# Sample rows as stacked halves, Newton roots for the attention tails, and four gate projections moved later

## What was changed

1. The sample's rows (jobs `r == PT` of v, q, k, gv, mq and the two of O) are made from stacked halves: `h_lo` of the sample lies beside `h_hi` in 64 added columns, so that one stationary tile of 128 columns holds both, and 16 matmuls take the place of 24. The low half comes out in rows 64 to 127 of the bank; ScalarE copies it to SBUF, VectorE adds it to rows 0 to 63, and only then the job's own readers run. Sample jobs change places with neighbours in gv (second last), mq (second) and the second half of O (second last).
2. The eight tails of the prompt's attention lose ScalarE's four square roots. VectorE makes a first guess by integer operations (3 instructions, `tail_guess`), GpSimdE three Newton steps (12 instructions on 128x4, each waiting for the one before), and VectorE's reciprocal falls away.
3. The gate projections 20 to 23 go from the units 20 to 23 to the steps 32 and 33 and to the start of the sample, where two S jobs stood; all 15 S jobs now lie in the loop over the sequences, two in each of the first seven.
4. `page_transposes(0)` goes from between the steps 32 and 33 to behind step 33. On the queue of SyncE `load_slot(9)` goes behind the first two pages of values, the table `comb` and `page_keys(2)`; the table is loaded there and not at the start.
5. The transposes and the copy of the last k rows go behind the first gate projection. `ring_high_of(PA0)` goes ahead of the last `norm_evict` of Q.

```diff
-    add("V", [("rows", "gv", r) for r in range(PT + 1)])
+    add("V", [("rows", "gv", r) for r in (*range(PT - 1), PT, PT - 1)])
-    add("Q", [("rows", "mq", r) for r in range(PT + 1)])
+    add("Q", [("rows", "mq", r) for r in (0, PT, *range(1, PT))])
-    add("O", [("out", r, j) for j in range(2) for r in range(PT + 1)])
+    add("O", [("out", r, 0) for r in range(PT + 1)] + [("out", r, 1) for r in (*range(PT - 1), PT, PT - 1)])
-FILL_A = [1] * 24 + [0] * 10
+FILL_A = [1] * 20 + [0] * 12 + [1, 1]
-FILL_S = [2 if b < 5 else 1 for b in range(NB)]
+FILL_S = [2] * 7 + [1]
...
+            def tail_newton(k):          # GpSimdE
+                x, y, a = ostat[:, 0, :], ostat[:, 2, :], ohalf[:, :]
+                pool.wait_ge(guessed, k + 1)
+                for i in range(3):
+                    settle(pool.tensor_tensor(out=a, in0=y, in1=y, op=ALU.mult))
+                    settle(pool.tensor_tensor(out=a, in0=a, in1=x, op=ALU.mult))
+                    settle(pool.tensor_scalar(a, a, -0.5, 1.5, ALU.mult, ALU.add))
+                    end = pool.tensor_tensor(out=y, in0=y, in1=a, op=ALU.mult)
+                    if i < 2:
+                        settle(end)
+                end.then_inc(oroot_done, 1)
+            for k in range(PT - 1):
+                tail_newton(k)
             pool.wait_ge(sc_read, 2 * NU)
...
                 pool.wait_ge(new_keys, x + 1)
+            tail_newton(PT - 1)
...
             page_keys(0)                 # SyncE
-            load_slot(9)
...
             page_values(1)
+            sp.wait_ge(pv_done, NU)
+            sp.dma_start(comb, tab["comb"]).then_inc(comb_in, 16)
+            page_keys(2)
+            load_slot(9)
             sp.wait_ge(new_keys, 2)
...
-            page_keys(2)
             page_keys(3)
...
+            def sample_product(n, kind, bank):   # TensorE
+                w_hi, w_lo, _ = W4[kind]
+                for k in range(KD):
+                    both = h_hi[:, k, NP_TOK:T + NS_TOK]
+                    nc.tensor.matmul(bank[:, :], both, w_hi[:, k, :], start=(k == 0), stop=False)
+                    end = nc.tensor.matmul(bank[:, :], both, w_lo[:, k, :], start=False, stop=(k == KD - 1))
+                end.then_inc(hv_full[n % 2], 1)
...
                 if u < NU:
                     scores(u)
-                if u == 0:
-                    norm_transposes(STAGE["X"][-1])
                 if v >= 0:
                     weights_transposed(v, 0)
                 for n in fill_A(u):
                     heavy(n)
+                if u == 0:
+                    norm_transposes(STAGE["X"][-1])
...
             attention_step(NU)
+            attention_step(NU + 1)
             pe.wait_ge(sc_read, 2 * NU)
             page_transposes(0)
-            attention_step(NU + 1)
-            for n in STAGE["S"][0:2]:
-                heavy(n)
+            heavy(STAGE["A"][22])
             sample_scores(0)
             page_transposes(1)
+            heavy(STAGE["A"][23])
...
+                    if sample_rows(n):           # ScalarE, rows jobs; the same for out jobs
+                        nc.scalar.copy(low_rows_of(n), bank[NS_TOK:P, :]).then_inc(low_rows, 1)
+                        act.wait_ge(rows_added, sample_rows(n))
...
-                for h in range(H):               # ScalarE, tail_root_A
-                    end = nc.scalar.activation(ostat[:, 1, h:h + 1], ostat[:, 0, h:h + 1], ACT.Sqrt,
-                                               bias=ssq[:, h:h + 1], scale=1.0 / P)
-                end.then_inc(oroot_done, 1)
+                end.then_inc(squares_done, 1)
...
             norm_evict(STAGE["Q"][NB - 1])       # ScalarE
+            ring_high_of(PA0)
             norm_evict(STAGE["Q"][NB])
-            ring_high_of(PA0)
...
+                if sample_rows(n):               # VectorE
+                    dve.wait_ge(low_rows, sample_rows(n))
+                    nc.vector.tensor_tensor(out=bank[0:NS_TOK, :], in0=bank[0:NS_TOK, :], in1=low_rows_of(n), op=ALU.add)\
+                        .then_inc(rows_added, 1)
...
+            def tail_guess(k):                   # VectorE
+                x, y = ostat[:, 0, :], ostat[:, 2, :]
+                dve.wait_ge(squares_done, k + 1)
+                settle(nc.vector.scalar_tensor_tensor(out=x, in0=x, scalar=1.0 / P, in1=ssq[:, :], op0=ALU.mult, op1=ALU.add))
+                settle(nc.vector.tensor_scalar(y.bitcast(I32), x.bitcast(I32), 1, None, ALU.logical_shift_right))
+                nc.vector.tensor_scalar(y.bitcast(I32), y.bitcast(I32), -1, 0x5F3759DF, ALU.mult, ALU.add).then_inc(guessed, 1)
...
             page_evict(0)
+            tail_guess(PT - 1)
             tail_scale(PT - 1)
-            for n in STAGE["S"][0:2]:
-                heavy(n)
+            heavy(STAGE["A"][22])
             dve.wait_ge(tabs_in, 32)
             sample_head(0)
             page_evict(1)
             sample_scale(0)
+            heavy(STAGE["A"][23])
```

More of the change, by code:

```diff
@@ L180, in fill_S @@
         return []
-    return [STAGE["S"][2 + sum(FILL_S[:b]) + x]]
+    return [STAGE["S"][sum(FILL_S[:b]) + x]]
 FILL_G = [2, 2, 2, 1, 2, 1, 2, 0]
@@ L445, in hv_wait_free, with sample_rows, low_rows_of @@
             eng.wait_ge(hv_free[n % 2], n // 2 + 1)
+        def sample_rows(n):
+            j = JOBS[n]
+            if (j[0], j[1]) == ("out", PT) or (j[0] == "rows" and j[2] == PT):
+                return sum(1 for x in JOBS[:n + 1] if (x[0], x[1]) == ("out", PT) or (x[0] == "rows" and x[2] == PT))
+            return 0
+        sample_low = h_hi[:, :, T:T + NS_TOK]
+        def low_rows_of(n):
+            kind = "out" if JOBS[n][0] == "out" else JOBS[n][1]
+            return {"gv": at(TL, [W]), "mq": sq_m, "out": at(44544, [W])}.get(kind, sq)[0:NS_TOK, :]
         def bc(ap, k):
@@ L557, in _, with settle @@
                         pool.dma_start(mk_kept, mk_first).then_inc(mk_out, 16)
+            steps = [0]
+            def settle(ins):
+                steps[0] += 1
+                ins.then_inc(newton, 1)
+                pool.wait_ge(newton, steps[0])
+            def tail_newton(k):
[11 more added lines that the diff above has]
+                tail_newton(k)
             pool.wait_ge(sc_read, 2 * NU)
@@ L861, in heavy @@
                         pe.wait_ge(h_split, t + 1)
+                    if t == PT:
+                        sample_product(n, kind, bank)
+                        return
                     a_hi, a_lo, _ = tile_of(t)
@@ L869, in heavy @@
                         pe.wait_ge(mt_split, r + 1)
+                    if r == PT:
+                        sample_product(n, f"o{x}", bank)
+                        return
                     a_hi, a_lo = m_first if r == 0 else (h_hi[:, :, c], h_lo[:, :, c])
@@ L1033, in sample_weights @@
                     end = nc.tensor.matmul(TR[0:m, j * P:(j + 1) * P], Ps[b % 2][:, j * P:j * P + m],
-                                           small["comb"][:, :], start=True, stop=True)
+                                           comb, start=True, stop=True)
                 end.then_inc(tr_full, 1)
@@ L1445, in _ @@
                     ring_high_of(0)
-            norm_evict(STAGE["X"][-1])
-            for i in range(2):
-                act.wait_ge(rows_out[i], ROWS_OUT[i])
             def tail_copy(k):
@@ L1522, in _ @@
                     tail_root_A(A_END[u])
+                if u == 0:
+                    norm_evict(STAGE["X"][-1])
+                    for i in range(2):
+                        act.wait_ge(rows_out[i], ROWS_OUT[i])
                 for n in fill_A(u):
@@ L1748, in _ @@
                     set_high("o1", r - 3)
+            for j in range(2):
+                n = job("out", PT, j)
+                hv_wait_full(act, n)
+                act.wait_ge(rows_added, sample_rows(n) - 1)
+                nc.scalar.copy(low_rows_of(n), HV[n % 2][NS_TOK:P, :]).then_inc(low_rows, 1)
         @block.vector
@@ L1858, in tile_low @@
                 dve.wait_ge(h_high, t + 1)
+                if t == PT:
+                    hi, _, whole = tile_of(t)
+                    low((hi, sample_low, whole))
                 low(tile_of(t)).then_inc(h_split, 1)
@@ L2048, in _ @@
             ring_low_of(MZ0)
+            heavy(job("rows", "gv", PT))
             hv_wait_full(dve, STAGE["V"][-1])
@@ L2302, in merged_low @@
                 dve.wait_ge(mt_high, r + 1)
+                for x in range(2) if r == PT else []:
+                    low((hi[:, 4 * x:4 * x + 4, :], sample_low[:, 4 * x:4 * x + 4, :], merged_half(x, slice(r * P, r * P + n))))
                 for x in range(2):
```

50 lines of the change are left out of this document (35 added, 15 removed).

## The program it belongs to

```python
def layer(x, mem_k, mem_v, past_k, past_v, S0, pos0, l, ...):
    h = rmsnorm(x, norm_x)
    proj = h @ w_in
    (aq, ak, av, az, gq, gk, gv, gz, gr, mq, mz, gl) = jnp.split(proj, ...)
    aq, ak = rmsnorm(aq, g_qa), rmsnorm(ak, g_ka)
    oa = diff_attention(aq, k_all, v_all, q_pos, k_pos, lam_val, block)   # causal, ALiBi, paged past
    oa = rmsnorm(oa, g_oa) * (1.0 - lam_init)
    ua = (oa * jax.nn.silu(az)) @ w_branch[0]
    log_a = jax.nn.log_sigmoid(gr @ w_a2 + b_a) / G_GATE_TAU
    ob, S = gla_chunked(gq, gk, gv, log_a, S0, chunk)
    ub = (rmsnorm(ob, g_ob) * jax.nn.silu(gz)) @ w_branch[1]
    om = cross_attention(rmsnorm(mq, g_qm), mem_k, mem_v)                # 256 memory tokens
    um = (om * jax.nn.silu(mz)) @ w_branch[2]
    merged = sigmoid(g_a) * ua + sigmoid(g_b) * ub + sigmoid(g_m) * um
    return x + merged @ w_o, new_k, new_v, S
```

## The kernel as it stood

| what | us |
|---|---|
| three executions, median (lowest, highest) | 1357.0 (1356.37, 1358.52) |
| the profiled execution | 1358.5 |
| its span from first to last instruction | 1356.7 |
| TensorE matmuls busy | 1292.0 (95%) |
| VectorE busy | 546.9 (40%) |
| ScalarE busy | 477.3 (35%) |
| GpSimdE busy | 108.5 (8%) |
| mean granted clock of TensorE | 0.986 |

### One profiled run, no edit

The page is one execution under the profiler, slowest core; times in us unless marked ns, Lnnn a source line. Parts: engine busy times, 40 slices in busy tenths (PEclk is TensorE's granted clock), DMA queues, the critical chain, the costliest instruction groups (busy, mean ns, idle before and its releaser), DMA issues.

```text
span 1356.7 us, 19404 instructions
## 1 busy us (share of the span) xinstructions
PE 1292.0 (95%) x7846; PEld 1115.6 (82%) x7846; DVE 546.9 (40%) x1187; ACT 477.3 (35%) x1064; POOL 108.5 (8%) x126
## 2 busy tenths in 40 slices
PE   6999999999877899999899999999999999999998
PEld 5778788888756786788777887788999999999876
DVE  5654344566673325277743443312222222222411
ACT  5543223655665225256632433212221111212200
POOL 0010000000001000000111000000122221222000
PEclk9999999999998899999899999999999999999999
DMA  8432111110004331101212303431011131110422
GB/s 273 145 101 82 47 39 44 32 32 20 13 0 153 92 114 33 32 24 45 80 49 69 103 24 105 129 113 47 24 47 48 47 109 47 47 48 17 155 86 70
DMA packets 89930, 94.47 MB, mean 70 GB/s; under 512 B 8498, under 2 KB 64626, under 8 KB 89714
## 3 DMA queue, kind: packets, MB, share of 16 engines
q1 hardware_dynamic: 85506, 79.33, 19.3%
q0 software_dynamic: 4336, 13.90, 2.8%
HBM read 79.32 MB, written 13.89 MB: 69 GB/s over the span
## 4 chain that ended last, share of the span: by engine, by line
PE 87%; ACT 5%; DVE 4%; issue 2%; DMA 1%; SPq 0%; POOLq 0%; POOL 0%; ACTq 0%; DVEq 0%
PE heavy L835 14%; PE heavy L837 14%; PE heavy L836 14%; PE heavy L847 9%; PE heavy L849 8%; PE heavy L848 8%; PE heavy L897 4%; PE scores L947 2%; PE attended L967 1%; PE transposed L956 1%; PE scores L1208 1%; PE transposed L924 1%; PE scores L1107 1%; PE attended L1226 1%; ACT arena L1496 1%
## 5 line engine op out<-in xcount | busy, mean ns | idle before, releaser
L1369 ACT ACTIVATE arena<-heavy 128x364 f32<-128x364 f32 (+1 forms) x108 | 50.9, 471 | 366.4 <-PE heavy L837 366.3
L835 PE MATMUL heavy<-h_hi,rc_hi 128*128 128x364 f32 (+1 forms) x384 | 131.9, 343 | 0.0
L836 PE MATMUL heavy<-h_lo,rc_hi 128*128 128x364 f32 (+1 forms) x384 | 127.4, 332 | 0.0
L837 PE MATMUL heavy<-h_hi,rc_lo 128*128 128x364 f32 (+1 forms) x384 | 127.4, 332 | 0.0
L835 PE MATMUL heavy<-h_hi,rp_hi 128*128 128x364 f32 (+1 forms) x384 | 126.3, 329 | 0.0
L836 PE MATMUL heavy<-h_lo,rp_hi 128*128 128x364 f32 (+1 forms) x384 | 126.1, 328 | 0.0
L837 PE MATMUL heavy<-h_hi,rp_lo 128*128 128x364 f32 (+1 forms) x384 | 126.1, 328 | 0.0
L1824 DVE SCALAR_TENSOR_TENSOR arena<-arena,heavy 128x364 f32<-128x364 f32 (+1 forms) x48 | 25.5, 532 | 211.4 <-PE heavy L837 211.4
L614 POOL TENSOR_TENSOR merged<-merged,arena 128x364 f32<-128x364 f32 (+1 forms) x48 | 66.8, 1392 | 441.7 <-DVE arena L1824 441.7
L835 PEld LDWEIGHTS heavy<-h_hi,rc_hi 128*128 128x128 f32 x384 | 73.7, 192 | 4.0 <-issue 3.1
L836 PEld LDWEIGHTS heavy<-h_lo,rc_hi 128*128 128x128 f32 x384 | 73.6, 192 | 0.0
(11 more groups left out here) (312 smaller groups left out, 2896.5 us busy)
## 6 DMA issues: line engine op xcount, KB each, us to landing
out<-arena POOLq DMA_DIRECT2D x36, 256.0 KB, 3.3
rc_whole<-w_in SPq DMA_DIRECT2D x16, 512.0 KB, 3.9
rp_whole<-w_in SPq DMA_DIRECT2D x16, 512.0 KB, 4.0
arena<-x_prompt SPq DMA_DIRECT2D x8, 512.0 KB, 5.7
arena<-cache_k_a SPq DMA_DIRECT2D x16, 256.0 KB, 3.2
arena<-cache_v_a SPq DMA_DIRECT2D x16, 256.0 KB, 3.5
ra_whole<-w_in SPq DMA_DIRECT2D x8, 512.0 KB, 4.1
arena<-cache_mem_k SPq DMA_DIRECT2D x8, 512.0 KB, 4.6
```

The lines of the kernel that those rows point to most:

```text
L835: nc.tensor.matmul(out, a_hi, b_hi, start=(x == 0), stop=False)
L836: nc.tensor.matmul(out, a_hi, b_lo, start=False, stop=False)
L837: end = nc.tensor.matmul(out, a_lo, b_hi, start=False, stop=(x == len(terms) - 1))
L1369: nc.scalar.activation(tanh[m % 2][:, 0:cw], bank[:, 0:cw], ACT.Tanh, scale=0.5)\
```

## Measured

New time over old: 0.976, so faster.

The changed kernel takes **1325.9 us** (median of four executions, 1322.1 to 1326.9) where the kernel before, beside it, takes 1357.8: a ratio of 0.976, with a 95% interval of 0.974 to 0.978. That is 31.8 us less; forecast were 31.5. Run once more beside other kernels, it gives 1328.1 against 1357.4, ratio 0.978 (0.976 to 0.980). The profiled execution is the shortest of these eight: 1322.1 us, span 1320.3, mean clock 0.996.

What follows compares the result with a forecast made beforehand. TensorE was taken as the bound, busy 1292.0 of 1356.7 us. Terms of 31.5 us off the profiled 1358.5 give 1327.0, and with that execution 1.5 over its median, 1325.5 us; range 1317 to 1335.

Steps and rivals of the forecast that it cites:

- Halves: Sample jobs of q, gv, mq, v and O: 16 matmuls for 24 save TensorE time, 5.4 + 0.9 + 3.1 = 9.4 us.
- Opening: Attention's start: first gate projection and scores cover the last k tile's chain of about 4.8 us; gain 5.6 us.
- Roots and units: Attention units: tails without ScalarE's table loads and roots gain 5.0 us in units 20 to 31, 0.7 before; sum 5.7.
- Step 32 to the first sequence: Attention's end to the sample: moved projections and page remove waits, 3.3 us stays at the sample's weights; gain 8.0 us.
- rival (b): Last tail: GpSimdE's steps take 1.0 us each, so the root comes late, + 8.9 us, 1334; chance 0.10.
- SyncE's queue: Loads moved in the queue: page 3 of values has 5.7 us in place of 11.6; costs 0.3 us, bounds 0 and 1.
- Memory branch: First memory job: ScalarE's earlier split removes the 2.85 us wait, 1.3 us wait for table load and exponentials remains; gain 3.1.
- Rival (a): Attention tails from unit 20: GpSimdE's steps slow VectorE's combinations by contention, 1.2 us per tail, 1329 us; chance 0.10.

## Afterwards

### Why the prediction was right, and where its steps were not

The time was right, 1325.5 against 1325.9, and so were the places of the gains. Some terms were mis-sized, in both directions; that they end so close is in part luck.

**Halves, 9.4 forecast:** 10.3 in the profile. v gave 0.9, the others 1.9 each, about as priced; the last store costs 0.1 more than before (2.31 us to landing, 2.21 before), not the 0.5 that I took off. What the prediction lacked is the clock: nearly the same work saved is 5.0 us in one kernel and 8 to 11 in the other.

**Opening, 5.6:** 6.0, and undoing the order alone puts 5.4 of it back at that place. Halves without that order gain almost nothing at the sample's k rows (the wait grows to 3.87), as the chain of 4.8 us in the prediction says.

**Roots and units, 5.7:** 4.9 (1.4 and 3.5). Waits of 9.7 us were forecast for the units 20 to 31; there are 10.5, since VectorE's maxima, combinations and tails add a few of 0.2 to 0.5. The clock there gave less than the 1.4 that I took. But the price of the roots themselves is not in this number: it is net of the four waits that the moved projections uncover. By the experiments the roots are worth 9.5 us in the old order and 15 in the new.

**Step 32 to the first sequence, 8.0:** 11.5. The wait at the weights is 2.47 instead of 3.3, and no half clock follows, where I kept 2.5 us; in the profiles of two other kernels with the same wait (ScalarE's split behind the copy, the earlier tails doubled) some does follow. Of GpSimdE's steps I took 0.26 us each and 3.1 for twelve; they start every 0.28 us, and from the guess to VectorE's product it takes 3.5 us (timeline of GpSimdE, last tail):

```profile
404.25 0.20 POOL L590 TENSOR_TENSOR ohalf<-ostat 128x4 f32<-128x4 f32 x1 [3.04 <-DVE ostat L1997]
404.53 0.20 POOL L591 TENSOR_TENSOR ohalf<-ohalf,ostat 128x4 f32<-128x4 f32 x1
...
407.34 0.20 POOL L593 TENSOR_TENSOR ostat<-ostat,ohalf 128x4 f32<-128x4 f32 x1
```

So the row that I chose, the small copy of the earlier trace rows, was the right neighbour, and rival (b) with 1 us a step fell. The gain is the order's, as booked: 10.5 of the 11.5 us come with the roots on ScalarE too. What the sum does not show is that the order needs the roots moved for what it leaves behind, the units 20 to 31. From scores(1) to stage V the order without the roots takes 312.73 us, the kernel before 308.59, the roots without the order 298.93 (293.70 with the halves' and the k rows' changes as well), all together 291.76 to 294.02.

**SyncE's queue, -0.3:** worse than my bound of -1. Page 3 of values had the 5.7 us that I had worked out, but load and pages took 6.2, and page 5 of keys, which stands behind them in the queue, was not in my sum: 1.5 us of waits in the profile, and the key page alone 1.8 us in the second one. The stretch still gained 0.4, as the half clock at the first sequence's start went.

**Memory branch, 3.1:** 2.9, with the wait of 1.33 us for the softmax that was expected as the next late thing.

**Rival (a):** two engines at the same memory. It fell in its size, and the engine that waits here is GpSimdE. The combinations keep their mean beside the doubled steps (group of VectorE, units 0 to 31, in the kernel before and in the one with the earlier tails doubled), while GpSimdE's own step is longer beside one (timelines of GpSimdE and of VectorE, changed kernel; the two combinations are of 0.75 and 0.61 us):

```profile
L1950 DVE SCALAR_TENSOR_TENSOR arena<-arena,coef 128x512 f32<-128x512 f32 x14 | 10.5, 752 | 0.5
...
L2043 DVE SCALAR_TENSOR_TENSOR arena<-arena,coef 128x512 f32<-128x512 f32 x20 | 14.9, 751 | 0.6
```

```profile
361.89 0.20 POOL L591 TENSOR_TENSOR ohalf<-ohalf,ostat 128x4 f32<-128x4 f32 x1
362.18 0.57 POOL L592 TENSOR_SCALAR ohalf<-ohalf 128x4 f32<-128x4 f32 x1
...
361.94 1.28 DVE L2042 SCALAR_TENSOR_TENSOR arena<-arena,coef 128x512 f32<-128x512 f32 x2
```

The step that starts at 362.18, inside the first combination (361.94 to 362.70), ends at 362.75, 0.05 us behind it. The other long steps of this kernel end so too, 0.05 to 0.06 us behind an instruction of VectorE with two SBUF inputs that had started before them. The Trainium skill's rule that instructions of VectorE with two SBUF inputs contend with GpSimdE ("GPSIMD Engine Reference", Specifications) agrees with the 0.57 us of the second row; that section does not say which of the two engines waits. Beside the long adds of the earlier trace rows it is VectorE whose instructions are longer, 1314 ns against 738.

**What stays open:** the sum of the terms in the profile is 36.4 and the medians differ by 29 to 32. The executions of one kernel with nearly the same waits differ by up to 6 us in time, most of it with the clock; the same 70 matmuls behind the same wait run at 1.00 in one execution and at 0.70 in the next. What decides that is not settled by these runs. The profile of the changed kernel is its fastest execution: the terms were too low by 5 us against it, and the usual execution loses about as much to half clock. So the prediction's match to 0.4 us is better than its terms.

### What to carry to other kernels

Take a small serial computation off the engine that the busiest engine waits for before spending cover on it: the roots were worth 9 to 15 us. Price a moved cover at both ends: the new order gained 10.5 us where the projections went and, while the roots still stood on ScalarE, lost 11.7 where they had been. When a load is moved in a queue, follow not only the transfer behind it but the one after that as well. Where several evictions and one short chain share an engine, issue the instruction on which the busiest engine waits ahead of the evictions; with one load moved behind two pages, that gave 3 to 5 us more.

### What the runs showed of the hardware

A small GpSimdE instruction (128x4, with one input or two) takes 0.20 us and the next dependent one starts 0.28 us after it. When it starts inside VectorE's combination of two maps (0.75 us), it ends 0.05 us behind that one, after 0.57 us in the row shown, and the combination does not slow (751 ns on average against 752). Sixteen matmuls with 128 stationary columns save 1.9 us a job against 24 with 64. Twelve waits of about 0.77 us in 65 us of the attention, with TensorE busy for 54.3 of them, left the clock at 2.4 GHz throughout, while the end of the GLA stage, the same 70 matmuls behind the same wait of 2.1 us, was granted 1.00 in one execution and 0.70 in another.
